# Feed-forward inputs rewritten with 1/rms while the second weight chunk is multiplied

## The diff under test

The first two input units of each feed-forward still take the unnormalized inputs. While TensorE is in the second, VectorE makes `xs` = x times gain times 1/rms for each of the eight feature tiles (in the last tiles of `fl`, unused until later), ScalarE writes its high part over `xh[k]` once the second unit's matmuls have read that tile (`x_used`), and VectorE the low part over `xl[k]`. The second unit runs its gate and up tiles side by side, k by k, and the third waits for the rewritten tiles one by one. Gates 0 and 1 and their products are still multiplied by 1/rms; the later gates go from PSUM straight to Silu, and the output tiles straight into the residual. ScalarE and VectorE take these steps in one written order, with the products of the first two units in between.

```diff
         fh = place("fh", [P, FT, S], F32R)
         fl = place("fl", [P, FT, S], F32R)
+        xs = at("xs", [P, KT, S], F32, arena + (2 * FT - KT) * 4 * S)
...
-            def ffn(name, n, late, next_gain=None):
-                norm(n, splits=not late)
-                if late:
-                    act.wait_ge(norm_bc, n + 1)
-                    nc.scalar.activation(r_bc[:], ps[:, 7], ACT.Copy).then_inc(r_copied, 1)
+            def ffn(name, n, next_gain=None):
+                norm(n, splits=False)
+                act.wait_ge(norm_bc, n + 1)
+                nc.scalar.activation(r_bc[:], ps[:, 7], ACT.Copy).then_inc(r_copied, 1)
                 unit, chunk = UNIT0[name], CHUNK0[name]
-                split = SPLIT0[name]
-                gate0 = 0 if name == "ffn1" else FT
-                with act.Fori(0, FT // 2) as i:
+                split, rewritten = SPLIT0[name], SPLIT0[f"norm{n}b"]
+                gate0, x0, scaled0 = (0, 0, 0) if name == "ffn1" else (FT, KT - 1, 2)
+
+                def late_gate(c):
+
+                    act.wait_ge(gate_scaled, scaled0 + c + 1)
+                    nc.scalar.activation(gate[:, c], gate[:, c], ACT.Silu).then_inc(ff_gate, 1)
+
+                def f_high(c):
+
+                    act.wait_ge(tmp_ready, split + c + 1)
+                    nc.scalar.activation(fh[:, c], tmp[:, c], ACT.Copy).then_inc(high_ready, 1)
+
+                act.wait_ge(tile_done, 2 * (unit + 1))
+                take_high(chunk + 2)
+                for k in range(KT):
+                    act.wait_ge(tmp_ready, rewritten + k + 1)
+                    if k < KT - 1:
+                        act.wait_ge(x_used, x0 + k + 1)
+                    else:
+                        act.wait_ge(tile_done, 2 * (unit + 2))
+                    nc.scalar.activation(xh[:, k], xs[:, k], ACT.Copy).then_inc(high_ready, 1)
+                    if k == 4:
+                        late_gate(0)
+                f_high(0)
+                take_high(chunk + 3)
+                late_gate(1)
+                f_high(1)
+                with act.Fori(1, FT // 2) as i:
                     for u in range(2):
-                        if late:
-                            act.wait_ge(gate_scaled, i * 2 + (gate0 + u + 1))
-                            nc.scalar.activation(gate[:, u], gate[:, u], ACT.Silu).then_inc(ff_gate, 1)
-                        else:
-                            act.wait_ge(tile_done, i * 4 + (2 * unit + 2 * u + 1))
-                            act.wait_ge(tmp_ready, i * 2 + (split + u - 1))
-                            nc.scalar.activation(gate[:, u], ps[:, 2 * u], ACT.Silu).then_inc(ff_gate, 1)
+                        act.wait_ge(tile_done, i * 4 + (2 * unit + 2 * u + 1))
+                        act.wait_ge(banks_free[u], i * 2 + (unit + 2))
+                        nc.scalar.activation(gate[:, u], ps[:, 2 * u], ACT.Silu).then_inc(ff_gate, 1)
                         act.wait_ge(tile_done, i * 4 + (2 * unit + 2 * u + 2))
                         take_high(chunk + 2 + u, i)
...
-            def ffn(name, n, late):
+            def ffn(name, n):
                 unit, chunk = UNIT0[name], CHUNK0[name]
-                if late:
-                    first_feature_unit(unit, chunk, (xh, xl), SPLIT0[f"norm{n}"], n)
-                    norm_spread(n)
-                else:
-                    norm(n)
-                    first_feature_unit(unit, chunk, (xh, xl), SPLIT0[f"norm{n}"])
-                feature_unit(0, unit, chunk, 1, both_x)
-                with pe.Fori(1, FT // 2) as i:
+                first_feature_unit(unit, chunk, (xh, xl), SPLIT0[f"norm{n}"], n)
+                norm_spread(n)
+                claim(0, unit, 1)
+                chunk_ready(0, chunk, 1)
+                for k in range(KT):
+                    for t in range(2):
+                        cols = slice((t * KT + k) * P, (t * KT + k + 1) * P)
+                        last = products(ps[:, 2 + t], (wh[1][:, cols], wl[1][:, cols]), (xh[:, k], xl[:, k]),
+                                        k == 0, k == KT - 1)
+                        if k == KT - 1:
+                            last.then_inc(tile_done, 1)
+                    if k < KT - 1:
+                        last.then_inc(x_used, 1)
+                first_feature_unit(unit + 2, chunk + 2, (xh, xl), SPLIT0[f"norm{n}b"])
+                feature_unit(0, unit + 2, chunk + 2, 1, both_x)
+                with pe.Fori(2, FT // 2) as i:
                     for u in range(2):
                         feature_unit(i, unit, chunk, u, both_x)
...
-            def residual(n, unit, scale_of, whole_unit, late=False, gain=None):
+            def residual(n, unit, scale_of, whole_unit, gain=None):
...
                     y_in = ps[:, 2 * u + t]
-                    if late:
-                        y_in = gate[:, m % 2]
-                        link(nc.vector.tensor_tensor(y_in, ps[:, 2 * u + t], r_bc[:], ALU.mult))
...
-            def ffn(name, n, gain, late=False, next_gain=None):
-                if late:
-                    raw_done(f"norm{n}")
-                    dve.wait_ge(r_copied, 1 if name == "ffn1" else 2)
-                else:
-                    norm(n, gain)
-                unit, split = UNIT0[name], SPLIT0[name]
+            def ffn(name, n, gain, next_gain=None):
+                unit, split, rewritten = UNIT0[name], SPLIT0[name], SPLIT0[f"norm{n}b"]
                 gate0 = 0 if name == "ffn1" else FT
-                with dve.Fori(0, FT // 2) as i:
+                raw_done(f"norm{n}")
+
+                def low_x(k):
+
+                    dve.wait_ge(high_ready, rewritten + k + 1)
+                    nc.vector.tensor_tensor(xl[:, k], xs[:, k], xh[:, k].bitcast(F32), ALU.subtract
+                                            ).then_inc(low_ready, 1)
+
+                def gate_late(c):
+
+                    dve.wait_ge(tile_done, 2 * (unit + c) + 1)
+                    nc.vector.tensor_tensor(gate[:, c], ps[:, 2 * c], r_bc[:], ALU.mult).then_inc(gate_scaled, 1)
+
+                def up_late(c):
+
+                    dve.wait_ge(ff_gate, gate0 + c + 1)
+                    dve.wait_ge(tile_done, 2 * (unit + c + 1))
+                    link(nc.vector.tensor_tensor(tmp[:, c], ps[:, 2 * c + 1], gate[:, c], ALU.mult))
+                    dve.sem_inc(banks_free[c], 2)
+
+                def f_late(c):
+
+                    link(nc.vector.tensor_tensor(tmp[:, c], tmp[:, c], r_bc[:], ALU.mult))
+                    dve.sem_inc(tmp_ready, 1)
+
+                def low_f(c):
+
+                    dve.wait_ge(high_ready, split + c + 1)
+                    nc.vector.tensor_tensor(fl[:, c], tmp[:, c], fh[:, c].bitcast(F32), ALU.subtract
+                                            ).then_inc(low_ready, 1)
+
+                dve.wait_ge(r_copied, 1 if name == "ffn1" else 2)
+                for k in range(KT):
+                    nc.vector.scalar_tensor_tensor(out=xs[:, k], in0=x[:, k], scalar=gain[:, k:k + 1], in1=ps[:, 7],
+                                                   op0=ALU.mult, op1=ALU.mult).then_inc(tmp_ready, 1)
+                    if k:
+                        low_x(k - 1)
+                    if k == 3:
+                        gate_late(0)
+                    elif k == 6:
+                        up_late(0)
+                low_x(KT - 1)
+                f_late(0)
+                gate_late(1)
+                low_f(0)
+                up_late(1)
+                f_late(1)
+                low_f(1)
+                with dve.Fori(1, FT // 2) as i:
                     for u in range(2):
-                        if late:
-                            dve.wait_ge(tile_done, i * 4 + (2 * unit + 2 * u + 1))
-                            dve.wait_ge(tmp_ready, i * 2 + (split + u - 1))
-                            nc.vector.tensor_tensor(gate[:, u], ps[:, 2 * u], r_bc[:], ALU.mult
-                                                    ).then_inc(gate_scaled, 1)
                         dve.wait_ge(ff_gate, i * 2 + (gate0 + u + 1))
                         dve.wait_ge(tile_done, i * 4 + (2 * unit + 2 * u + 2))
                         dve.wait_ge(low_ready, i * 2 + (split + u - 1))
...
-                link(nc.vector.tensor_tensor(gate[:, 1, toks], ps[:, 2 + c, 0:HALF], r_bc[:, toks], ALU.mult))
-                nc.vector.scalar_tensor_tensor(out=x[:, KT - 1, toks], in0=gate[:, 1, toks], scalar=0.5,
+                nc.vector.scalar_tensor_tensor(out=x[:, KT - 1, toks], in0=ps[:, 2 + c, 0:HALF], scalar=0.5,
```

More of the change, by code:

```diff
@@ L416, in build @@
         ada_cols = sem("ada_cols")
-        ada_read = sem("ada_read")
         lam_ready = sem("lam_ready")
@@ L506, in build @@
         y_pool = sem("y_pool")
+        x_used = sem("x_used")
         SPLIT0 = {}
         n = 0
-        for name, count in (("norm0", 8), ("norm1", 8), ("norm2", 8), ("ffn1", FT), ("norm3", 8), ("norm3b", 8),
```

(15 more changed lines are left out.)

## The computation

```python
def rmsnorm(x, g):
    x32 = x.astype(jnp.float32)
    y = x32 * lax.rsqrt(jnp.mean(x32 * x32, axis=-1, keepdims=True) + EPS)
    return y.astype(x.dtype) * g

def swiglu(h, w_in, w_out):
    gate, up = jnp.split(h @ w_in, 2, axis=-1)
    return (jax.nn.silu(gate) * up) @ w_out

# D_FF = 2816; x is 512 x 1024
x = x + 0.5 * swiglu(rmsnorm(x, ffn1_norm[l]), ffn1_w_in[l], ffn1_w_out[l])
...
x = x + 0.5 * swiglu(rmsnorm(x, ffn2_norm[l]), ffn2_w_in[l], ffn2_w_out[l])
return rmsnorm(x, final_norm)
```

## Where the time went without the edit

| | |
|---|---|
| time, median of 3 runs | 1739.92 us (1739.91 to 1739.98) |
| span of the profiled execution | 1738.3 us |
| its granted TensorE clock, mean share of full speed | 0.999 |
| TensorE busy | 1718.6 us, 99% |
| VectorE, ScalarE, GpSimd busy | 743.0, 679.3, 749.5 us (43%, 39%, 43%) |
| ScalarE's high copy of a 2048-column weight chunk (L714) | 1916 ns mean |
| GpSimd's subtraction for half a chunk (L625) | 2401 ns mean |

### Profiler output for the unedited kernel

How to read it: one execution, slowest core, us unless ns; L and a number is a source line. 1 busy time by engine, 2 the same in 40 slices (tenths; PEclk the granted TensorE clock), 3 DMA queues, 4 the chain that set the end, 5 groups by cost and what they waited for, 6 DMA issues and landing times.

```text
span 1738.3 us, 21890 instructions
## 1 busy us (share of the span) xinstructions
PE 1718.6 (99%) x8429; PEld 1407.6 (81%) x8429; DVE 743.0 (43%) x926; ACT 679.3 (39%) x879; POOL 749.5 (43%) x326
## 2 busy tenths in 40 slices
PE   7999999999999999999999999999999999999998
PEld 5677787777788888888889888888888888888887
DVE  4645765755766333332330634741113433333123
ACT  4445763635564333332333322232223433333233
POOL 1342735242334544444444444434444444444442
PEclk9999999999999999999999999999999999999999
DMA  9613215112113222222332322222222232222222
GB/s 358 236 70 149 74 50 224 67 61 85 49 49 121 97 97 97 97 89 84 100 109 103 121 87 100 79 97 97 97 97 97 82 112 97 97 97 74 86 97 82
DMA packets 35050, 180.74 MB, mean 104 GB/s; under 512 B 4486, under 2 KB 6668, under 8 KB 19372
## 3 DMA queue, kind: packets, MB, share of 16 engines
q1 hardware_dynamic: 30876, 166.09, 26.7%
q10 hardware_dynamic: 4112, 13.80, 2.1%
HBM read 177.78 MB, written 2.10 MB: 103 GB/s over the span
## 4 chain that ended last, share of the span: by engine, by line
issue 43%; PE 28%; POOL 25%; SPq 1%; DMA 1%; ACT 1%; DVE 1%; POOLq 0%; DVEq 0%; ACTq 0%
POOL wl_both L625 25%; PE ps L1180 4%; PE ps L1478 3%; PE ps L1182 3%; PE ps L1181 3%; PE ps L1480 3%; PE ps L1479 3%; PE ps L1545 1%; PE ps L1519 1%; SPq L544 1%; DMA ada_w<-w_ada 1%; PE ps L1532 1%; PE ps L1556 0%; PE ps L1320 0%; PE ps L1242 0%
## 5 line engine op out<-in xcount | busy, mean ns | idle before, releaser
L625 POOL TENSOR_TENSOR wl_both<-raw_both,wh_both 128x1024 fp32r<-128x1024 f32 (+1 forms) x256 | 609.2, 2401 | 731.7 <-ACT wh_both L714 727.7
L1180 PE MATMUL ps<-xh,wh_both 128*128 128x512 f32 x1200 | 470.4, 392 | 1.2 <-POOL wl_both L647 1.2
L1182 PE MATMUL ps<-xh,wl_both 128*128 128x512 f32 x1200 | 467.1, 389 | 0.0
L1181 PE MATMUL ps<-xl,wh_both 128*128 128x512 f32 x1200 | 467.1, 389 | 0.0
L714 ACT ACTIVATE wh_both<-raw_both 128x2048 fp32r<-128x2048 f32 x127 | 243.3, 1916 | 494.0 <-PE ps L1182 484.1
L1180 PEld LDWEIGHTS ps<-xh,wh_both 128*128 128x128 f32 x1200 | 225.3, 188 | 55.5 <-issue 7.9
L1182 PEld LDWEIGHTS ps<-xh,wl_both 128*128 128x128 f32 x1200 | 225.3, 188 | 47.0
L1181 PEld LDWEIGHTS ps<-xl,wh_both 128*128 128x128 f32 x1200 | 225.3, 188 | 45.8
L647 POOL TENSOR_TENSOR wl_both<-raw_both,wh_both 128x1024 fp32r<-128x1024 f32 x46 | 114.2, 2499 | 206.9 <-ACT wh_both L868 138.0
L1180 PE MATMUL ps<-fh,wh_both 128*128 128x512 f32 (+1 forms) x374 | 141.2, 377 | 0.1
L1181 PE MATMUL ps<-fl,wh_both 128*128 128x512 f32 (+1 forms) x374 | 140.8, 376 | 0.0
(11 more groups left out here) (315 smaller groups left out, 2423.7 us busy)
## 6 DMA issues: line engine op xcount, KB each, us to landing
raw_both<-ffn_in_stream SPq DMA_DIRECT2D x44, 1024.0 KB, 4.7
raw_both<-mixer_stream SPq DMA_DIRECT2D x40, 1024.0 KB, 4.7
raw_both<-layer_stream SPq DMA_DIRECT2D x36, 1024.0 KB, 6.0
raw_both<-ffn_out_stream SPq DMA_DIRECT2D x32, 704.0 KB, 4.0
ada_w<-w_ada SPq DMA_DIRECT2D x16, 512.0 KB, 11.2
ada_late<-w_ada ACTq DMA_DIRECT2D x16, 512.0 KB, 5.4
gate_w<-w_ada ACTq DMA_DIRECT2D x4, 1024.0 KB, 12.8
next_w<-w_ada SPq DMA_DIRECT2D x7, 512.0 KB, 9.2
```

What stands on the lines that cost most here:

```text
L625: last = nc.gpsimd.tensor_tensor(wl[u][:, cols], raw[u][:, cols], wh[u][:, cols].bitcast(F32), ALU.subtract)
L1180: nc.tensor.matmul(bank_ap, w0, x0, start=first, stop=False)
L1181: nc.tensor.matmul(bank_ap, w0, x1, start=False, stop=False)
L1182: return nc.tensor.matmul(bank_ap, w1, x0, start=False, stop=last)
```

## Expected

TensorE, busy 99% of the span, was taken to bound the kernel. Two stalls of 5.2 us less 0.4 at the end gave +10.0 us, so 1749.9 us, range 1744.0 to 1753.5.

## Measured

The edit cost 0.76% of the run time.

| | before | after |
|---|---|---|
| time, median | 1739.95 us (1739.91 to 1740.25, 4 runs) | 1752.81 us (1752.25 to 1754.79, 4 runs) |
| ratio, 95% interval | | 1.0076 [1.0064, 1.0088] |
| span of the profiled execution | 1738.3 us | 1751.1 us |
| mean granted clock | 0.999 | 0.997 |

The account below looks back on a forecast made before the run.

Parts of the forecast that it names:

- two waits of 5.2 us each: Each feed-forward, before the third chunk: TensorE idles 5.2 us, from 1389.0 until the first up product frees banks 0 and 1.
- The queue in front of the up product: VectorE from about 1379.1: seven rewrites at 0.75, six subtractions and gate and up at 0.69, together 10.8 us.
- The two waits of the queue for ScalarE: First subtraction waits about 0.9 us behind the weight copy; Silu with its table load delays the sixth copy about 0.5.
- GpSimd beside VectorE: While GpSimd splits the third chunk (5.2 us), two VectorE subtractions take 2.35 us each, about 3 us more.
- The end: Behind the last matmul: one VectorE multiplication of 0.42 us on the path goes, counted as -0.4 us.
- What the change was to save: VectorE multiplications per gate from the third chunk and per output tile; off the path except 0.42 us at the end.
- The way that was named for a time that is not slower: Subtractions run at 0.69 between GpSimd's halves, ScalarE waits hide behind rewrites; stall about 1.5 us each, 1742.5 us in all.

## Afterwards

### Why the prediction was right, and what its sum missed

**The main cause** of the 12.9 us is the place of one instruction. TensorE's third unit reuses the PSUM banks of the first, and these come free with the first up product, which the change put on VectorE behind seven rewrites (x times gain times 1/rms), six subtractions for the low parts and a gate product. It ran 14.5 us behind the start of the copy of 1/rms instead of 2.7. TensorE stood idle 4.42 us in each feed-forward, 8.8 us in all, and lost about 3.9 us more by running at a lower clock right behind each wait. With that product moved to the front, together with the gate product and the Silu that it needs, and the rest of the change in place, the kernel took 1739.46 us against 1739.81 before, a ratio of 0.9998 [0.9988, 1.0007].

**What was forecast.** 1749.9 us, from two waits of 5.2 us each for exactly these banks, less 0.4 us at the kernel's end. Measured: 1752.81 us. The mechanism was right in its steps; the sizes were off by -1.6 us for the two waits, +3.9 for the clock and +0.3 at the end. That the total came so near is in part luck: the waits forecast too long made up for part of the clock, which the sum put at nothing, and no step of the prediction works out the upper end of its range, 1753.5.

- *The wait, 5.2 us forecast, 4.42 measured.* The queue in front of the up product was summed from the lengths of its instructions, 0.75 us for a rewrite and 0.69 for a subtraction. In the trace such a pair starts 1.26 us after the one before it (rewrites at 1394.13 and 1395.39), not 1.44: the rows of neighbouring instructions overlap. The two waits of the queue for ScalarE were 0.91 and 0.64 us, forecast as 0.9 and 0.5. VectorE also began 0.63 us behind the start of the copy of 1/rms, forecast as 0.87.
- *GpSimd beside VectorE, 3 us forecast for two subtractions.* They took 2.46 and 2.22 us instead of 0.68, 3.3 us more. With GpSimd's work on that weight chunk cut to 128 columns of each half (so that most of the chunk's low part was left out), they took 0.96 and 0.68, each wait fell to 1.38 us and the time to 1742.88.
- *The clock, not in the sum at all.* Before the wait the granted clock was 1.00; in the 3.4 us behind it 0.59, with matmuls 0.43 us apart where they are 0.23 at full clock, so at 1.2 instead of 2.4 GHz for most of it. The first 12 matmuls behind the wait took 4.44 and 5.16 us in the two feed-forwards; where 20 small matmuls of constants filled the wait, the same 12 took 2.91 and 2.83. That is 1.5 and 2.3 us, 3.9 in all. With the wait so filled the median was 1749.92 us, 2.9 less, and the span of the profiled execution 4.1 us shorter.
- *The end, -0.4 us forecast, -0.12 measured.* The multiplication of 0.42 us behind the last matmul did go, but the sums that need its result stand behind ten small matmuls of constants in TensorE's order, which start 0.48 us behind the last fp32 matmul before and after.

Together 8.84 + 3.9 - 0.12 = 12.6 us, of 12.8 us between the two profiled spans.

**What the change was to save** was worth nothing: VectorE's busy time fell from 743.0 to 729.9 us and ScalarE's from 679.3 to 661.4, both under half of the span, while TensorE is busy 98% of it. Without the waits, with the product moved to the front, the kernel took the same time as before.

**The way that was named for a time that is not slower** (subtractions of 0.69 us between GpSimd's halves and ScalarE's two waits hidden, so that each wait of TensorE is 1.5 us, 1742.5 us in all) did not come. Its sum was also off: without the 3 us and the 0.9 and 0.5 us of the main forecast, a wait of 5.2 falls to 0.8 and not to 1.5. With GpSimd's part nearly taken out, but ScalarE's two waits in place, each wait was 1.38 us and the kernel 0.17% slower than before.

The Trainium skill, "SBUF — State Buffer", section "Who interferes with whom", says that a VectorE instruction with two SBUF inputs and a GpSimd instruction that reads SBUF exclude each other, and that one with at most one SBUF input does not contend. The trace agrees: the subtractions (two inputs in SBUF) were lengthened to 2.46 and 2.22 us, and the rewrite between them (1389.46), with one input tile in SBUF and one in PSUM, stayed at 0.73.

### What to carry to other kernels

When work is moved into a stage that the bottleneck engine runs without a wait, list what that stage must set free for the next one, and put the releasing instruction ahead of all new work in its engine's order; here the place of one 0.69 us product, with the gate and Silu that it needs, was worth about 13 us. Price a wait of TensorE with the half clock that may stand behind it: 4.4 us idle cost 5.9 and 6.8 us. Sum a queue by the distance from start to start, not by the lengths of its rows.

### What the runs showed of the hardware

- Behind an idle time of 4.42 us TensorE ran at the lower of its two clock levels, so that 12 matmuls took 4.44 and 5.16 us in the two feed-forwards instead of 2.91 and 2.83; behind one of 1.38 us the granted clock stayed at 1.00. The cost is not the same every time, because the clock does not fall at the same point: in the first wait it was 1.00 to the end (580.00 to 584.60) and the first matmuls still started 0.29 to 0.33 us apart before they went to 0.43; in the second it was 0.79 already within the wait (1395.00 to 1399.40). In one run with the same two waits, in which only a weight copy had changed its place, the 12 matmuls took 5.29 us both times.
- Small matmuls of constants into an unused part of a bank kept the clock at full through the same wait. The Trainium skill, "TensorE: Matmul & The Clock Gate", section "What's actually happening", describes this as a gate that is throttled by default and released by activity; the granted clock of 0.59 behind the idle wait and 1.00 behind the filled one agree.
- ScalarE's 1.28 us table load ran right before the first Silu (1395.54), whose input had been ready for 1.3 us by then; load and Silu, 1.9 us together, held up the next copy, and VectorE by 0.64 us. It is not every Silu behind a copy that brings a load: the second one, at 1404.63 right behind a weight copy, had none.
